# Linear attention's update and outputs set between the contraction steps of the input projection

### What is the reference?

```python
h = rms_norm(x, norm_mix[l])
proj = h @ w_in[l]
a_q, a_k, a_v, a_r, a_glr, b_gate, b_in, c_q, c_k, c_v = jnp.split(proj, split_points, axis=-1)
...
def step(state, inp):
    qb, kb, vb, gb = inp
    b = jnp.cumsum(gb, axis=2)
    o_inter = jnp.einsum('bhik,bhkv->bhiv', qb * jnp.exp(b), state)
...
    scores = jnp.einsum('bhik,bhjk,bhijk->bhij', qb, kb, decay)
    o_intra = jnp.einsum('bhij,bhjv->bhiv', scores, vb)
    b_last = b[:, :, -1]
    k_dec = kb * jnp.exp(b_last[:, :, None, :] - b)
    state = jnp.exp(b_last)[..., None] * state + jnp.einsum('bhjk,bhjv->bhkv', k_dec, vb)
    return state, o_inter + o_intra
```

### Which lines change?

The product's contraction steps can now be issued in ranges. Behind a chunk's product n, the state update stands between steps 5 and 6 of product n+1 (counted from 0), head 0's output between steps 6 and 7, and head 1's output after that product, behind what else stands there. Head 2's output stands between steps 0 and 1 of product n+2, and head 3's between steps 1 and 2. The instructions are the same; their order on TensorE differs.

```diff
-def product(pe, out, w_hi, w_lo, x_hi, x_lo, x_ready=None, ready_before=0):
+def product(pe, out, w_hi, w_lo, x_hi, x_lo, steps, x_ready=None, ready_before=0):
     n = len(w_hi)
-    for k in range(n):
+    for k in steps:
...
-            def project(n):
+            def begin(n):
                 t, b = place(n)
-                p = t % 2
...
+            def project(n, first, last):
+                t, b = place(n)
+                p = t % 2
+                ins = product(pe, banks[bank_of(n)][:, :],
...
+                              range(first, last), x_ready if n < FIRST and t == 0 else None, KT * b)
+                if last == KT:
+                    ins.then_inc(product_done, 1)
...
-            def gl_output(j):
-                pe.wait_ge(scores_ready, j + 1)
-                if j == 0:
-                    pe.wait_ge(gl_zeroed, 2)
-                for m in range(GP):
-                    for b in range(2):
-                        h = 2 * m + b
...
+            def gl_output(j, h):
+                if h == 0:
+                    pe.wait_ge(scores_ready, j + 1)
+                    if j == 0:
+                        pe.wait_ge(gl_zeroed, 2)
+                m, b = h // 2, h % 2
+                out = s_bank[b][:, GP * CH + m * DV:GP * CH + (m + 1) * DV]
+                pe.matmul(out, scores[:, h, :], v_tok[:, h * DV:(h + 1) * DV], start=True, stop=False)
+                ins = pe.matmul(out, q_start[64 * b:64 * b + DK, j % 2, m, :], state[64 * b:64 * b + DK, j % 2, m, :],
+                                start=False, stop=True)
+                if h == GH - 1:
+                    ins.then_inc(o_done, 1)
...
             for n in range(PROJECTS):
-                project(n)
+                begin(n)
+                done = 0
+                if n - 2 in GL_AT:
+                    project(n, 0, 1)
+                    gl_output(GL_AT.index(n - 2), 2)
+                    project(n, 1, 2)
+                    gl_output(GL_AT.index(n - 2), 3)
+                    done = 2
+                if n - 1 in GL_AT:
+                    project(n, done, 6)
+                    gl_update(GL_AT.index(n - 1))
+                    project(n, 6, 7)
+                    gl_output(GL_AT.index(n - 1), 0)
+                    done = 7
+                project(n, done, KT)
...
                 if n - 1 in GL_AT:
-                    gl_update(GL_AT.index(n - 1))
-                    gl_output(GL_AT.index(n - 1))
+                    gl_output(GL_AT.index(n - 1), 1)
```

More of the change, by code:

```diff
@@ L1002, in project @@
                         pe.wait_ge(bank_free, n + 7)
[L1003 to L1006, removed]
+            def project(n, first, last):
+                t, b = place(n)
+                p = t % 2
+                ins = product(pe, banks[bank_of(n)][:, :],
+                              [w_hi[:, p, k, :] for k in range(KT)], [w_lo[:, p, k, :] for k in range(KT)],
+                              [x_hi[:, k, blk(b)] for k in range(KT)], [x_lo[:, k, blk(b)] for k in range(KT)],
+                              range(first, last), x_ready if n < FIRST and t == 0 else None, KT * b)
+                if last == KT:
+                    ins.then_inc(product_done, 1)
             def sum_squares(b):
@@ L2217, in _ @@
                             [mix_hi[b % 2][:, k, :] for k in range(KT)],
-                            [mix_lo[b % 2][:, k, :] for k in range(KT)]).then_inc(product_done, 1)
+                            [mix_lo[b % 2][:, k, :] for k in range(KT)], range(KT)).then_inc(product_done, 1)
                     if b and m == 0:
```

### Where does the old version spend its time?

One profiled execution on the slowest core, in us unless ns is written; L12 is line 12 of the kernel. 1 busy time (PEld: TensorE's weight loads), 2 busy tenths in 40 slices (PEclk: granted clock), 3 DMA queues, 4 the chain that ended last, 5 costly groups with the idle time before them and its releaser, 6 DMA issues.

```text
span 2501.5 us, 33413 instructions
## 1 busy us (share of the span) xinstructions
PE 2423.3 (97%) x11962; PEld 1945.1 (78%) x11962; DVE 1701.1 (68%) x2335; ACT 1134.5 (45%) x2012; POOL 960.3 (38%) x768
## 2 busy tenths in 40 slices
PE   7999999999999998999899999999999999999997
PEld 6777777777777876787688888878778887887885
DVE  6455447776255676354788887778978888886655
ACT  6534353332145655323544444444664444445444
POOL 1111103342045774133465565332535655651211
PEclk9999999999999998999999999999999999999999
DMA  4332324453398424647122332388542223227764
GB/s 172 114 101 93 103 77 147 146 158 126 124 312 279 143 69 152 205 168 271 72 106 108 115 114 101 131 300 268 172 140 105 106 105 118 111 90 257 229 194 142
DMA packets 190116, 378.17 MB, mean 151 GB/s; under 512 B 17136, under 2 KB 61184, under 8 KB 180736
## 3 DMA queue, kind: packets, MB, share of 16 engines
q1 hardware_dynamic: 189952, 376.04, 44.3%
HBM read 252.00 MB, written 123.98 MB: 150 GB/s over the span
## 4 chain that ended last, share of the span: by engine, by line
PE 41%; DVE 7%; issue 2%; ACT 2%; POOL 1%; DMA 0%; ACTq 0%; DVEq 0%; SPq 0%; POOLq 0%
PE ff_bank L78 14%; PE ff_bank L80 13%; PE ff_bank L79 13%; DVE ff_y_gate L2919 2%; DVE ff_ring L2932 2%; DVE ff_ring L2880 1%; ACT ff_y_gate L2722 1%; DVE ff_b_lo L2874 1%; ACT ff_e L2699 0%; DVE ff_u L2903 0%; DVE ff_u L2901 0%; DVE ff_x_first L2953 0%; DVE ff_b_raw L2865 0%; DVE ff_y_val L2919 0%; ACT ff_ring L2689 0%
## 5 line engine op out<-in xcount | busy, mean ns | idle before, releaser
L79 PE MATMUL ff_bank<-ff_b_lo,ff_ring 128*128 128x512 f32 x1232 | 480.7, 390 | 0.0
L78 PE MATMUL ff_bank<-ff_b_hi,ff_ring 128*128 128x512 f32 x1056 | 416.9, 395 | 17.4 <-ACT ff_e L2699 12.8
L80 PE MATMUL ff_bank<-ff_b_hi,ff_ring 128*128 128x512 f32 x1056 | 412.3, 390 | 0.0
L70 PE MATMUL ip_bank<-ip_x_hi,ip_w_hi 128*128 128x512 f32 x736 | 306.5, 416 | 13.9 <-DVE ip_x_lo L721 13.9
L71 PE MATMUL ip_bank<-ip_x_lo,ip_w_hi 128*128 128x512 f32 x736 | 296.1, 402 | 0.0
L72 PE MATMUL ip_bank<-ip_x_hi,ip_w_lo 128*128 128x512 f32 x736 | 295.6, 402 | 0.0
L79 PEld LDWEIGHTS ff_bank<-ff_b_lo,ff_ring 128*128 128x128 f32 x1232 | 232.1, 188 | 47.3 <-issue 0.5
L78 PEld LDWEIGHTS ff_bank<-ff_b_hi,ff_ring 128*128 128x128 f32 x1056 | 198.8, 188 | 74.7 <-issue 30.1
L78 PE MATMUL ff_bank<-ff_ring,ff_ring 128*128 128x512 f32 x616 | 242.2, 393 | 5.3 <-DVE ff_ring L2932 5.3
L80 PE MATMUL ff_bank<-ff_ring,ff_ring 128*128 128x512 f32 x616 | 240.3, 390 | 0.0
L79 PE MATMUL ff_bank<-ff_ring,ff_ring 128*128 128x512 f32 x616 | 240.3, 390 | 0.0
(11 more groups left out here) (314 smaller groups left out, 4992.5 us busy)
## 6 DMA issues: line engine op xcount, KB each, us to landing
ff_raw<-in_slabs SPq DMA_DIRECT2D x44, 1024.0 KB, 4.8
proj_t<-ip_staged SPq DMA_DIRECT2D x92, 256.0 KB, 2.7
a_t<-ff_y_val SPq DMA_DIRECT2D x44, 512.0 KB, 2.6
t_t<-ff_t_sum SPq DMA_DIRECT2D x88, 256.0 KB, 2.0
ff_raw_ring<-t_t SPq DMA_DIRECT2D x56, 256.0 KB, 3.9
ff_raw_ring<-s_t SPq DMA_DIRECT2D x52, 256.0 KB, 3.2
rp_tables<-in_rope SPq DMA_DIRECT2D x24, 512.0 KB, 4.4
ff_raw_ring<-in_w_down SPq DMA_DIRECT2D x46, 256.0 KB, 3.5
```

Source lines behind the costliest of these rows:

```text
L70: pe.matmul(out, w_hi[k], x_hi[k], start=(k == 0), stop=False)
L78: pe.matmul(out, w_hi, x_hi, start=first, stop=False, skip_group_check=resumed)
L79: pe.matmul(out, w_hi, x_lo, start=False, stop=False, skip_group_check=resumed)
L80: return pe.matmul(out, w_lo, x_hi, start=False, stop=last, skip_group_check=resumed)
```

### How fast was the old version?

| | |
|---|---|
| median of 3 runs | 2500.26 us (2493.27 to 2502.30) |
| profiled execution, its own time | 2503.24 us |
| its span | 2501.5 us |
| TensorE matmul busy (PE) | 2423.3 us, 97% of the span |
| TensorE weight load busy (PEld) | 1945.1 us, 78% |
| VectorE busy (DVE) | 1701.1 us, 68% |
| ScalarE busy (ACT) | 1134.5 us, 45% |
| GpSimd busy (POOL) | 960.3 us, 38% |
| mean granted TensorE clock | 0.979 of full speed |

### What happened to the run time?

New time over old: 0.9936, so faster.

The changed kernel takes 2482.78 us (median of 12 runs, 2479.48 to 2490.69), against 2500.08 us before (12 runs beside them, 2490.01 to 2506.62): a ratio of 0.9936, with a 95% interval of 0.9921 to 0.9950, so 0.64% or 17.3 us less. The profiled executions have spans of 2478.8 and 2501.5 us. In the changed kernel `product` is on lines 68 to 70, the update on L1084, an output's two matmuls on L1095 and L1096, the turn of the normalised outputs on L1106.

What follows compares the result with a forecast made beforehand. The prediction took TensorE to bound the stage, counted the rearrangement as nothing and two thirds of about 21 us of lost clock as recovered, 14 us: 2500 less 14 is 2486 us, range 2474 to 2501.

Steps and rivals of the forecast that it cites:

- TensorE bounds the stage: Between 300 and 647 us, linear attention among the projection's products: TensorE busy 345.62 of 347.00 us, so its work is the path.
- The rearrangement: Breaking up the 3.60 us piece of update and four outputs exposes a load behind each part, hides one ahead: counted nothing.
- The 0.33 us: First step of the product behind the piece: 0.33 us instead of 0.24 us, its weight load exposed behind a short matmul.
- About 21 us of cycles: In the stage of 347 us, mean granted clock 0.94: 0.06 of the cycles lost, about 21 us.
- Two thirds of it: Share of the clock loss recovered by full-width matmuls between the parts, turns, scores and gates staying whole: 14 us.
- The strongest way to the other side: Half clock remains and TensorE waits for tokens or masked scores, 0.7 us in each of 16 chunks: 2511 us; slower 0.06.

### Why was the prediction right?

The main cause of the 0.64% is TensorE's clock. In the kernel before, the chunk's state update and four outputs were one piece of 3.60 us of short matmuls, and behind ten of the sixteen pieces of the profiled execution TensorE ran at 1.2 instead of 2.4 GHz for a while; that lost 22.2 us. In the changed kernel's profiled execution no such stretch is left in the stage (the projection from product 45 on), which is 18.4 us shorter. Over the runs, the median of the mean granted clock is 0.981 in 25 runs of the kernel before and 0.988 in the 12 of the changed one; 0.007 of 2490 us is 17 us, and the medians differ by 17.3. The cause was shown from four sides. With the cuts alone, nothing started earlier and the normalised outputs turned one product later, the kernel took 0.9937 of the time before; with that later turn alone 0.9996; with the whole piece moved to the earlier place 0.9982; and with redundant full-width matmuls put into the old piece, the stage's half-clock stretches vanished, and the time rose by 31 us where the added matmuls cost 43.8 us at full clock (2.74 us in each of 16 chunks).

- TensorE bounds the stage, so what it does is on the path. Right: its busy time stayed at 344.76 of 347 us, and the time saved in the stage was not lost behind it: the projection of the profiled execution ended 20.2 us earlier, and its span is 22.7 us shorter. (The medians, 17.3 us apart, are the better measure of the gain: the profiled execution before took 3.2 us more than its median, the one after 2.2 us less.)
- The rearrangement was counted as nothing, a load exposed behind each part against one hidden ahead of it. Right: at full clock chunk 6 to chunk 7 took 22.81 us before and 22.84 us after. (The 0.33 us that the prediction gives for a product's first step is that of the step's first matmul.)
- About 21 us of cycles were thought lost, from a mean clock of 0.94 over 347 us. Right: the 1 us stretches sum up to 22.2.
- Two thirds of it were thought to come back, 14 us, since the turns, scores and gates stay whole; no row stood behind the two thirds. This term was sized too small: the medians gave back 17.3 us, and in the profiled execution the stage's granted clock is 1.00, so that the groups that stayed whole brought no half clock there by themselves. That the stage is 18.4 us shorter and not 22.2 has two reasons. A half-clock stretch counted as 1.71 us cost 1.52 us of time (24.41 us against 22.89 us for the same chunk), which makes the 22.2 us about 19.7, an estimate from this one chunk; and the waits rose from 1.4 to 2.2 us. The remaining 0.5 us were not traced.
- The strongest way to the other side was that the earlier update and first output would make TensorE wait for VectorE, 0.7 us in every chunk. The mechanism is there and the size is not: TensorE waited for masked scores three times, 2.2 us in all. With the cuts made but the parts starting later, the wait went to another place and cost more: TensorE waited 7.7 us for normalised outputs, a long half clock came with each of the two longest waits, and all of the gain was lost (1.0023 of the time before). Once those outputs were turned one product later, the same cuts gave 0.9937. So the early start is one way to keep that wait away, and not the cause of the gain.

The Trainium skill, on the page "TensorE: Matmul & The Clock Gate", section "HAM oscillation — how this bites in real kernels", tells of a half clock that comes again and again behind gaps in which TensorE waits for data from a DMA. The trace agrees for a gap, here one of waiting for VectorE: with the cuts made and the parts starting later, TensorE stood still for 3.6 us and the clock was 0.50 right behind. But the ten stretches of the kernel before stand at the ends of pieces in which TensorE had no gap (busy 2.00 of 2.00 us from 578 to 580 us, inside one of them); there the measurement says more than that section.

Open is why the uncut piece lost only 10.2 us when it was moved ahead (five stretches), and so whether the place has a share of its own: its ratio of 0.9982 has an interval from 0.9963 to 1.0000. Open is also what in the piece brings the half clock: its unbroken length, or the share of short matmuls in a longer stretch. A kernel with a single cut, meant to tell these apart, took 0.9988 (0.9973 to 1.0003), which decides nothing, and no run changed the kind of the short matmuls.

### What carries over to other kernels?

Read the granted clock by stage and then in short stretches, even where TensorE is busy all the time: here a piece of short matmuls, 3.60 us long, could cost another 1.7 to 3.4 us of lost clock behind it. Where the order of the work allows it, set such matmuls apart, between the steps of a long product, and look at what ends later for it: a wait that the spreading creates can bring the half clock back.

### What did the hardware show that was not expected?

- A TensorE without a recorded idle gap fell to half clock. Ahead of the half clock it had run a piece of short float32 matmuls of 96 columns, busy 2.00 of 2.00 us at a clock of 1.00.
- It is not every piece, nor always the same ones: ten of sixteen in one execution of the kernel before, nine with the normalised outputs turned later, five with the whole piece moved ahead. Over these three executions the piece of every chunk but one (chunk 9) brought the half clock at least once, so one execution's count says little. The kernel before spread from 2487.05 to 2502.42 us over 25 runs, with mean clocks of 0.986 to 0.979: in the main, the longer runs are those with the lower clock.
- Half clock can last: with the cuts made and the parts starting later, it held from about 478 to 495 us behind a wait of 3.6 us, though TensorE was busy 2.00 of 2.00 us again at 490 us, with further parts of short matmuls between.
